# Adding the second expert bias once at the end instead of in every expert block

### What does this kernel compute?

```python
def _clamped_swiglu(xb, w1, b1, w2, b2):
    hh = xb @ w1 + b1
    x_glu, x_lin = jnp.split(hh, 2, axis=-1)
    x_glu = jnp.minimum(x_glu, SWIGLU_LIMIT)
    x_lin = jnp.clip(x_lin, -SWIGLU_LIMIT, SWIGLU_LIMIT)
    act = x_glu * jax.nn.sigmoid(SWIGLU_ALPHA * x_glu) * (x_lin + 1)
    return act @ w2 + b2

# in moe_ffn, per block of 128 assignments of one expert
    ys = lax.map(expert_block, (xs, block_expert)).reshape(P, D)
    y_assign = ys[dest] * g_sorted[:, None].astype(ys.dtype)
    out = jax.ops.segment_sum(y_assign, tok_sorted, num_segments=N)
```

### What was edited?

The two bias products leave `down`, and so does VectorE's `select` for them (and its wait) in each step; the first product against the weights now starts the accumulation. In the tail VectorE copies the gates by token and expert, in their three bf16 parts, three times side by side (`gates3`, 96 columns per tile of tokens), TensorE turns them with 12 products of 128 columns against a bf16 identity, and ScalarE copies them out of PSUM (`gatesT`). Before the sum of each token tile, six products per tile, 24 in all, of 96 rows and 512 columns (gate part by bias parts, two halves of the width) start the accumulation. A bf16 copy of the identity is made once, before the routing.

```diff
--- before.py
+++ after.py
@@ -183,11 +183,13 @@
         y_sb = view(48, D)
         hot = view(52, NT * P).rearrange("p (t s) -> p t s", t=NT)
         selA = view(54, P // 2).bitcast(BF16)
-        selB = arena[:, 54 * 256 + P // 2:54 * 256 + P].bitcast(BF16)
 
         fin_x1 = w1_slots[:, 0:2, :].rearrange("p a (b n) -> p (a b) n", b=2)
         fin_gate2, fin_g = w1_slots[:, 2, 0:D], w1_slots[:, 2, D:2 * D]
         fin_sq = w1_slots[:, 3, 0:D]
+        ident_b = sb("ident_b", [P, P], BF16)
+        gatesT = view(38, 3 * S // 2).bitcast(BF16).rearrange("p (i n) -> p i n", i=3)
+        gates3 = view(41, 3 * NT * 3 * NE // 2).bitcast(BF16).rearrange("p (i t m) -> p i t m", i=3, t=NT)
         hotT = view(36, S).rearrange("p (t q) -> p t q", t=NT)
 
         fin_y = [(w1_slots[:, 4:6, :], w1_slots[:, 6:8, :], w2_slots[:, 0:2, :], w2_slots[:, 2:4, :])[t] for t in range(NT)]
@@ -259,11 +261,11 @@
         q_w1, q_w2, g_xg, b_yfree = (sem(n) for n in ("q_w1", "q_w2", "g_xg", "b_yfree"))
         st_x1, st_g2 = sem("st_x1"), sem("st_g2")
         (b_hot, b_tab, b_idx, b_gat, b_xps, b_xH, b_xL, b_sig, b_hread, b_act, b_aps, b_aH, b_aL, b_yev, b_sca,
-         b_selA, b_selB, b_sum, b_chain, b_cur, b_one, b_issued) = (sem("b_" + n) for n in (
+         b_selA, b_sum, b_chain, b_cur, b_one, b_issued) = (sem("b_" + n) for n in (
              "hot", "tab", "idx", "gat", "xps", "xH", "xL", "sig", "hread", "act", "aps", "aH", "aL", "yev",
-             "sca", "selA", "selB", "sum", "chain", "cur", "one", "issued"))
-        f_ld, f_pair, f_sum, f_sq, f_sd, f_o, f_zero, f_hot, f_turn, f_hotT, f_y, f_last, f_clear, f_base = (sem("f_" + n) for n in (
-            "ld", "pair", "sum", "sq", "sd", "o", "zero", "hot", "turn", "hotT", "y", "last", "clear", "base"))
+             "sca", "selA", "sum", "chain", "cur", "one", "issued"))
+        f_ld, f_pair, f_g3, f_gturn, f_gT, f_sum, f_sq, f_sd, f_o, f_zero, f_hot, f_turn, f_hotT, f_y, f_last, f_clear, f_base = (sem("f_" + n) for n in (
+            "ld", "pair", "g3", "gturn", "gT", "sum", "sq", "sd", "o", "zero", "hot", "turn", "hotT", "y", "last", "clear", "base"))
 
         x_rows = a["x"].rearrange("b (t p) d -> p (b t) d", p=P)
         wmod_r = a["w_mod"].rearrange("l (k p) (g n) -> (l k) p g n", p=P, g=6)
@@ -783,6 +785,8 @@
                 if c == 2:
                     act.wait_ge(f_turn, 1)
                     nc.scalar.activation(hotT, ps[:, 6, :].rearrange("p (t q) -> p t q", t=NT), ACT.Copy).then_inc(f_hotT, 1)
+                    act.wait_ge(f_gturn, 1)
+                    nc.scalar.activation(gatesT[0:96, :, :], ps[0:96, 0:3, :], ACT.Copy).then_inc(f_gT, 1)
 
             act.wait_ge(q_w2, last_b * 4 + 4)
             act.wait_ge(b_sca, last_b * 16)
@@ -1032,6 +1036,7 @@
                 if t == NT - 1:
                     V.memset(vtab[:, :, :, 7], 0.0)
                     link(V.tensor_copy(slot_no, cst[:, C_SLOT:C_SLOT + P]))
+                    link(V.tensor_copy(ident_b[:], ident))
                     dve.wait_ge(s["c_mod12"], 3)
                     route(0)
                 if t + 1 < NT:
@@ -1170,9 +1175,6 @@
                         one_hot(g + 1)
                     if k == 2 and tail:
                         swiglu(g)
-                        if not (isinstance(g, int) and g < 2):
-                            dve.wait_ge(q_w2, g * 4 - 4)
-                        select(selB, g - 1, b_selB)
                     if k == 4:
                         table(g + 1)
                     if k == 7 and tail:
@@ -1205,8 +1207,6 @@
             with dve.Fori(2, last_b + 1) as g:
                 step(g)
             swiglu(last_b + 1)
-            dve.wait_ge(q_w2, last_b * 4)
-            select(selB, last_b, b_selB)
 
             e_last = dve.value_load(egi[0:1, bass.ds(last_b, 1)], min_val=0, max_val=NE - 1)
             dve.wait_ge(b_tab, last_b + 2)
@@ -1215,6 +1215,10 @@
             for t in range(NT):
                 last = V.tensor_scalar(hot[:, t, :], slot_no, pos[:, t, bass.ds(e_last, 1)], None, ALU.is_equal)
             last.then_inc(f_hot, 1)
+            for i in range(3):
+                last = V.tensor_copy(gates3[:, i, :, :].rearrange("p t (j e) -> p t j e", j=3),
+                                     vtab[:, :, None, :, 4 + i].to_broadcast([P, NT, 3, NE]))
+            last.then_inc(f_g3, 1)
             low_a(last_b + 1)
             for c in range(4):
                 low_w2(last_b, c)
@@ -1590,12 +1594,9 @@
 
             def down(n, first=False):
 
-                pe.wait_ge(b_selB, n)
                 pe.wait_ge(b_aL, n)
                 if not first:
                     pe.wait_ge(b_yev, n)
-                for j in range(2):
-                    T.matmul(ps[:, 4 + j, :], selB[0:96, :], b_bf[:, 2048 + 512 * j:2560 + 512 * j], start=True, stop=False)
                 for c in range(4):
                     r = (KC + c) % NRING
                     pe.wait_ge(h_w2, n * 4 + (c - 3))
@@ -1606,7 +1607,7 @@
                             for h in range(2):
                                 at = 1024 * j + 512 * h
                                 last = T.matmul(ps[:, 4 + h, :], aT[:, x, 2 * c + j, :], w_ring[:, r, w, at:at + 512],
-                                                start=False, stop=(c == 3 and w == LO and j == 1))
+                                                start=(c == 0 and x == HI and w == HI and j == 0), stop=(c == 3 and w == LO and j == 1))
                     last.then_inc(q_w2, 1)
 
             pe.wait_ge(s["g_bf"], 6)
@@ -1630,16 +1631,28 @@
             for t in range(NT):
                 last = T.transpose(ps[:, 6, part(t)], hot[:, t, :], ident)
             last.then_inc(f_turn, 1)
+            pe.wait_ge(b_hread, last_b + 1)
+            pe.wait_ge(f_g3, 1)
+            for i in range(3):
+                for t in range(NT):
+                    last = T.matmul(ps[0:96, i, part(t)], gates3[:, i, t, :], ident_b[:],
+                                    start=True, stop=True)
+            last.then_inc(f_gturn, 1)
             down(last_b + 1)
 
             pe.wait_ge(b_hread, last_b + 1)
             pe.wait_ge(f_hotT, 1)
+            pe.wait_ge(f_gT, 1)
             for t in range(NT):
+                for h in range(2):
+                    for i in range(3):
+                        T.matmul(ps[:, 2 * t + h, :], gatesT[0:96, i, part(t)], b_bf[:, 2048 + 512 * h:2560 + 512 * h],
+                                 start=(i == 0), stop=False)
                 pe.wait_ge(l_fin[t], 16)
                 y = fin_y[t].rearrange("p a (b n) -> p (a b) n", b=2)
                 for r in (2, 3):
                     for h in range(2):
-                        T.matmul(ps[:, 2 * t + h, :], ident, y[:, r, 512 * h:512 * h + 512], start=(r == 2), stop=False)
+                        T.matmul(ps[:, 2 * t + h, :], ident, y[:, r, 512 * h:512 * h + 512], start=False, stop=False)
                 if t == 0:
                     pe.wait_ge(f_y, 1)
                 for h in range(2):
```

### What does the profiler show before the change?

How to read it: one execution, slowest core, us unless ns; L and a number is a source line. 1 busy time by engine, 2 the same in 40 slices (tenths; PEclk the granted TensorE clock), 3 DMA queues, 4 the chain that set the end, 5 groups by cost and what they waited for, 6 DMA issues and landing times.

```text
span 1604.4 us, 22427 instructions
## 1 busy us (share of the span) xinstructions
PE 1512.9 (94%) x6835; PEld 1185.6 (74%) x6836; DVE 1410.1 (88%) x1218; ACT 1030.8 (64%) x834; POOL 220.8 (14%) x133
## 2 busy tenths in 40 slices
PE   1899988669999999999999999999999999999997
PEld 1455577557888888888888888888888888888873
DVE  4398767669999999999999999999999999999987
ACT  1113644237777777777777777777777777777762
POOL 1000653000111111111111111111111111111110
PEclk9798979779999999999999999999999999999999
DMA  9933431666988984788888888889889984888866
GB/s 340 416 131 100 174 109 41 263 268 262 369 368 365 372 367 188 319 336 361 363 366 361 368 364 366 357 332 378 369 369 376 372 372 196 330 332 360 364 223 254
DMA packets 80052, 494.24 MB, mean 308 GB/s; under 512 B 13714, under 2 KB 14454, under 8 KB 26172
## 3 DMA queue, kind: packets, MB, share of 16 engines
q1 hardware_dynamic: 48908, 331.15, 50.3%
q10 hardware_dynamic: 19008, 138.42, 21.5%
q0 software_dynamic: 12112, 24.37, 4.4%
HBM read 489.15 MB, written 25.44 MB: 321 GB/s over the span
## 4 chain that ended last, share of the span: by engine, by line
PE 89%; DVE 6%; DMA 2%; issue 1%; ACT 1%; SPq 1%; DVEq 0%; POOL 0%; ACTq 0%; POOLq 0%
PE ps L1579 31%; PE ps L1608 23%; PE ps L1582 15%; PE ps L1321 5%; PE ps L1562 2%; PE ps L1573 2%; PE ps L1318 2%; PE ps L1555 2%; PE ps L1440 1%; DMA w_slots<-in_w_mod 1%; PE ps L1598 1%; PE ps L1315 1%; DMA arena<-in_x 1%; DVE arena L825 1%; PE ps L1278 1%
## 5 line engine op out<-in xcount | busy, mean ns | idle before, releaser
L717 ACT ACTIVATE w_ring<-w_slots 128x2048 fp32r<-128x2048 f32 x272 | 521.7, 1920 | 230.8 <-PE ps L1582 145.3
L1128 DVE TENSOR_TENSOR w_ring<-w_slots,w_ring 128x2048 fp32r<-128x2048 f32 x272 | 616.4, 2287 | 38.3 <-ACT w_ring L717 33.6
L1579 PE MATMUL ps<-w_ring,xT 128*128 128x512 f32 x2176 | 553.4, 396 | 0.0
L1579 PEld LDWEIGHTS ps<-w_ring,xT 128*128 128x128 f32 x2176 | 404.6, 188 | 84.8 <-issue 0.3
L1608 PE MATMUL ps<-w_ring,aT 128*128 128x512 f32 x1632 | 383.8, 394 | 0.0
L1608 PEld LDWEIGHTS ps<-w_ring,aT 128*128 128x128 f32 x1632 | 307.4, 188 | 67.1 <-issue 0.3
L1134 DVE TENSOR_TENSOR w_ring<-w_slots,w_ring 128x2048 fp32r<-128x2048 f32 x136 | 308.2, 2286 | 23.7 <-ACT w_ring L721 23.7
L721 ACT ACTIVATE w_ring<-w_slots 128x2048 fp32r<-128x2048 f32 x136 | 261.2, 1922 | 62.4 <-PE ps L1582 53.6
L1582 PE MATMUL ps<-w_ring,xT 128*128 128x512 f32 x1088 | 291.9, 390 | 0.0
L1582 PEld LDWEIGHTS ps<-w_ring,xT 128*128 128x128 f32 x1088 | 204.1, 188 | 44.0 <-DVE w_ring L1128 0.5
L488 POOL DMA_INDIRECT ys_scratch<-arena,cur_out x33 | 64.0, 1939 | 826.9 <-ACT arena L712 826.9
(11 more groups left out here) (266 smaller groups left out, 1176.8 us busy)
## 6 DMA issues: line engine op xcount, KB each, us to landing
w_slots<-in_exp_w SPq DMA_DIRECT2D x260, 1024.0 KB, 10.3
w_slots<-in_exp_w ACTq DMA_DIRECT2D x132, 1024.0 KB, 7.2
w_slots<-in_w_mod SPq DMA_DIRECT2D x16, 1024.0 KB, 18.6
w_slots<-in_w_in SPq DMA_DIRECT2D x8, 1024.0 KB, 20.8
w_slots<-in_w_mod SPq DMA_DIRECT2D x16, 512.0 KB, 5.2
w_slots<-ys_scratch SPq DMA_DIRECT2D x4, 2048.0 KB, 11.7
w_slots<-in_w_out SPq DMA_DIRECT2D x4, 1024.0 KB, 4.9
arena<-in_x SPq DMA_DIRECT2D x1, 2048.0 KB, 14.4
```

The lines of the kernel that those rows point to most:

```text
L717: nc.scalar.activation(w_ring[:, (k + off) % NRING, HI, :], w1_slots[:, k, :], ACT.Copy).then_inc(h_w1, 1)
L1128: V.tensor_tensor(w_ring[:, r, LO, :], w1_slots[:, k, :], w_ring[:, r, HI, :].bitcast(F32), ALU.subtract).then_inc(d_w1, 1)
L1579: T.matmul(ps[:, n, :], xT[:, x, k, :], w_ring[:, r, HI, 512 * n:512 * n + 512], start=False, stop=False)
```

### How fast was the old version?

| quantity | before |
|---|---|
| median of three runs | 1605.53 us (1605.43 to 1610.38) |
| the profiled execution's own time | 1606.39 us |
| its span in the trace | 1604.4 us |
| busy share of the span: PE, DVE, ACT | 94%, 88%, 64% |
| share of the chain that ended last: PE, DVE, DMA | 89%, 6%, 2% |
| products of the second bias in blocks (line 1598) | 68, in 34 blocks |
| first and last start of them | 388.5 us, 1560.4 us |

### What did the forecast say?

The prediction took TensorE to bound the expert loop, busy for all 36.13 us of a block. Its terms, -15.4 + 1.1 + 4.4 + 0.2 = -9.7 us, gave 1595.8 us, forecast as 1596 us, between 1592 and 1600.5.

### Did it help?

Change in run time: -0.47%.

| | before | changed |
|---|---|---|
| median | 1606.0 us (6 runs) | 1599.92 us (6 runs) |
| ratio to before, 95% interval | | 0.9953 (0.9943 to 0.9964) |
| span of the profiled execution | 1604.4 us | 1596.6 us |
| that execution's own time | 1606.39 us | 1598.45 us |

The kernel became faster by 0.47%, which is 7.5 us (5.8 to 9.2 us) where the ratio is applied to the median before. The two medians themselves are 6.1 us apart, and the two profiled executions differ by 7.8 us.

What follows compares the result with a forecast made beforehand.

Steps and rivals of the forecast that it cites:

- TensorE alone sets the block: Expert loop: TensorE busy all 36.13 us of a block, VectorE 34.25; work taken off TensorE shortens it to 35.68 us.
- the DMA engines would follow: Expert blocks: weights would have to flow 1.3% faster, from 359 to about 364 GB/s at a DMA share of 0.89.
- the copies on VectorE and ScalarE would hide in the tail: Tail: VectorE's gate copies fall into its idle time during the last two blocks' second products; ScalarE's fits between weight roundings.
- The two products of a block: Each block's `down`: removing two products at 0.227 us each saves 0.45 us a block, 15.4 us over 34 blocks.
- The 12 turns of the gates on TensorE: Tail, before the last `down`: 12 small turns on the path, about 0.09 us each, adding 1.1 us.
- The 24 bias products of the tail: Last stage: 24 products at 0.227 us are 5.4 us; 1.0 us hidden behind VectorE's late start, 4.4 us shows.
- The bf16 copy of the identity: Before the routing: making the bf16 identity adds about 0.2 us.
- The overpriced gain: Expert blocks: 15.4 us saved by taking two products from each of 34 blocks.
- the overpriced cost: Tail and routing: 1.1 us of turns, 4.4 us of bias products showing and 0.2 us for the bf16 identity.
- the net of -9.7 us: Whole kernel: -15.4 in the blocks, +1.1 and +4.4 in the tail, +0.2 before the routing, giving 1595.8 us.

### Why was the prediction right, and where its terms were off?

The forecast was 1596 us, between 1592 and 1600.5; 1599.92 us was measured, inside by 0.6 us. The mechanism held. That the sum of the terms came so near to what the traces give is luck in part, and the time lies so close to the upper end of the range that a little more of the scatter told below would have put it outside.

**What made the kernel faster.** TensorE bounds every expert block, and each block lost two products of 512 columns. In the 31 steady blocks the stretch fell from 1119.66 to 1106.44 us, 0.427 us a block, or 14.5 us for all 34. With the second bias left out altogether, in the blocks and in the tail, the steady part was 1106.43 us. That kernel measured 14.5 us less than the one before (11.2 to 17.7, so the close match is chance). Its trace and the trace of the kernel before that has the same slow restarts of TensorE's clock are 14.35 us apart from the first expert block on (1257.89 and 1272.24 us). That is the main cause.

**What took part of it back.** The tail (from the last block's turn of activations to the end) grew by 4.97 us when its new work alone was added to the kernel before, which as a whole took 5.3 us more (2.7 to 7.7). It is 0.64 to 0.68 us of small turns and 5.2 us of bias products, less 0.9 us in which VectorE, not TensorE, used to be late with the last token tile. At equal clocks the change is worth 14.5 - 4.9 = 9.6 us, an estimate put together from these pieces.

**Step by step.** The forecast said that TensorE alone sets the block and that VectorE, at 34.25 us of 36.13, does not. That held: with VectorE's select put back into each block and TensorE's products left out, the steady part stayed at 1106.44 us, with VectorE busy 6.2 us longer. It said that the DMA engines would follow, from 359 to about 364 GB/s: they moved 363 GB/s in a block. It said that the copies on VectorE and ScalarE would hide in the tail: TensorE's wait ahead of the one-hot turn was 2.75 us in both kernels, and no wait appears behind ScalarE's copy.

Four terms had another size. The two products of a block were priced at 0.227 us each, the mean of all 50 in that part of the block, and gave 15.4 us; they cost 0.2135 (half of 0.427), and 14.5 us in all. The price was an average over mostly float32 products, and the removed ones were bf16. The bf16 bias products in the changed tail follow each other every 0.217 us, the float32 ones of a weight tile every 0.227 us (2.72 us for twelve, 339.94 to 342.66 us in the kernel before). The removed products also had 96 rows where the others have 128; no run separates type from rows. These float32 products read the rounded kind of float32, `fp32r`, in which ScalarE and VectorE write the ring; the plain float32 products of the tail come every 0.43 us (eight in 3.44 us). The Trainium skill states in "TensorE: Matmul & The Clock Gate", section "Wait — 56ns, not 53.3ns?", that products at the full clock start N / 2.4 GHz and about 2.5 ns apart, 215.7 ns for 512 columns. The bf16 products of the tail, 0.217 us apart, agree with that within 2 ns; the rounded float32 ones are 11 ns slower.

The 12 turns of the gates on TensorE were priced at 0.09 us each, as near the float32 transposes, which in fact took 0.109 us (eight from 821.01 to 821.88); the turns are bf16 and took 0.053 us, 0.64 us for the forecast 1.1, at the full clock. The 24 bias products of the tail took 5.2 us for 5.4, of which 4.3 us showed for 4.4. The bf16 copy of the identity, made once before the routing, was put at 0.2 us, without a row for it, and cost nothing: VectorE did it in 0.23 us while it waited for the router's product anyway, and the wait behind it shrank from 2.73 to 2.46 us. The stretch of TensorE around it (285.26 to 297.99 us in the kernel before) takes 12.73 to 12.75 us in all seven traces, with the copy or without. The overpriced gain and the overpriced cost, 0.9 and 0.8 us, cancelled by luck, so the net of -9.7 us in the forecast stands against -9.6 us by the traces.

**Why the times showed less than that.** The first comparison of the changed kernel with the one before measured 7.5 us (5.8 to 9.2), a second one 8.5 us (6.6 to 10.4), and a variant with VectorE's select put back into the blocks, the same on TensorE, 10.1 us (6.1 to 14.1). The first two, weighted by their intervals, give 8.0 us (6.7 to 9.2), less than the 9.6 us of the traces. In single executions the clock of TensorE after a pause decides over several microseconds, which no term of the forecast covered. The first two blocks together took 64.96 us in one trace of the kernel before and 67.59 us in another; 67.20 and 64.77 us in two of the changed kernel. The tail of the changed kernel took 51.85 us at a granted clock of 0.95 in one trace and 53.40 us at 0.90 in the other. Its last `down`, 11.06 us, was the exception among seven traces; the other six have 12.23 to 12.70 us. At equal clocks the traces come near the sum: the two short starts, one of each kernel, have spans of 1604.4 and 1595.6 us, 8.8 us apart, and 9.3 us from the first expert block on, which the changed kernel reached 0.5 us later.

The stage ahead of the blocks adds scatter that no term of the forecast covered either. The first block's `up` starts at 332.96, 334.83 and 334.93 us in the three traces with the two products in the blocks, and at 335.21 to 335.79 us in the four without. Nothing that runs up to there was edited but the copy that cost nothing. Part of the spread lies near 275 us: in the trace with 332.96 us eight products took 1.94 us there, in the other six 2.59 to 2.87 us. So the 1.6 us between 8.0 and 9.6 us may lie in these stretches and in the chance of the restarts. That isn't shown: whether the later first block belongs to the change, and what the change might do to the odds of a long restart, stays open.

### What carries over to other kernels?

Where one engine is busy for the whole of a loop's period, each instruction taken from it is worth its spacing times the trips, but price it from rows of its own type: bf16 products of 512 columns here came every 0.2135 to 0.217 us, the rounded float32 ones beside them every 0.227 us. Work moved from a loop into the tail is paid nearly in full there when the same engine bounds the tail; look for how late the next engine took up the last tile (1.0 us here), since about that much is hidden (0.9 us here). For a change under one per cent, cut both traces at the same points and compare piece by piece with the granted clock beside it: the steady part agreed to 0.01 us between executions while the whole differed by several microseconds.

### What did the runs show of the hardware?

The restart of TensorE's clock after the same pause is not the same from execution to execution. Before the first expert block TensorE waits 3.6 us, and the granted clock from 300 to 334 us is 0.50, the lower level of 1.2 GHz, in both kernels (the kernel before first, columns as in the windows above):

```profile
300.00:334.00 34.00, 12.13 (x56) 11.44 (x56) 24.01 (x73) 9.11 (x8) 2.05 (x2) 0.50 0.73 278
...
300.00:334.00 34.00, 12.71 (x59) 11.58 (x57) 23.99 (x74) 9.12 (x8) 2.06 (x2) 0.50 0.74 280
```

The first weight tile's products in the kernel before, and the start of the next ones:

```profile
336.13 3.04 PE L1579 MATMUL ps<-w_ring,xT 128*128 128x512 f32 x8
339.01 1.09 PE L1582 MATMUL ps<-w_ring,xT 128*128 128x512 f32 x4
339.94 1.98 PE L1579 MATMUL ps<-w_ring,xT 128*128 128x512 f32 x8
```

and in the changed kernel, with the same pause before it:

```profile
336.72 3.98 PE L1583 MATMUL ps<-w_ring,xT 128*128 128x512 f32 x8
340.50 1.70 PE L1586 MATMUL ps<-w_ring,xT 128*128 128x512 f32 x4
342.04 2.00 PE L1583 MATMUL ps<-w_ring,xT 128*128 128x512 f32 x8
```

Eight products take 2.88 us from start to start in one and 3.78 us in the other, 0.47 us each, about twice the 0.227 us of the full clock; the next four took 0.93 and 1.54 us. The kernel before showed this longer form as well when it ran again (3.77 us). The Trainium skill, "TensorE: Matmul & The Clock Gate", section "What's actually happening", says that the gate watches a free-running window of activity that does not start with the kernel, so that the number of slow products varies from run to run; that the number varies, the pairs of traces bear out (2.88 and 3.78 us for the same eight products). The same shows after the pause of 2.75 us in the tail: the last `down` with its 48 products took 11.06 us in one trace of the changed kernel and 12.30 us in the other.
